# A retention layer's sample rows: value rows copied to all partitions by DMA, and group norm, transposes and state products in another order

## The chip, the cores and the metric

The kernel runs on the 8 cores of one Trainium2 chip. Each core has its own copy of the program; nothing is exchanged between cores. The metric is the device time of the slowest core in microseconds (us); the median of three runs is what is compared.

The engines of a core are named as the profile names them: PE multiplies matrices (PEld is its weight load), DVE and ACT work on rows elementwise, POOL is the general engine, SP mostly issues DMAs. Each runs its own list of instructions in order and waits on semaphores.

## What is computed

One inference step of two decoder layers: a retention mixer, a gated FFN, a short convolution mixer, another gated FFN. A prompt of 528 tokens and 8 decoding samples are processed; each core takes 66 prompt positions (with 6 ahead of them for the convolutions) and one sample, 73 rows in all, and one row more (row 73) for the sample's values. What matters here is the end of the retention mixer:

```python
scores = einsum('bhnd,bhmd->bhnm', q, k) * decay_mask
inner  = einsum('bhnm,bhme->bhne', scores, v)
cross  = einsum('bhnd,bhde->bhne', q, s_prev) * cross_decay
s_new  = exp(log_gamma * L) * s_prev + einsum('bhmd,bhme->bhde', k * k_decay, v)
o = (o - mean(o)) * rsqrt(var(o) + GN_EPS)          # per head
m = (silu(g) * o) @ w_out
```

For the sample (one token) `s_new` of a head is the old state, 256 x 512, times gamma, plus the outer product of the sample's key and value rows.

## The kernel before

Matmuls are in fp32 precision by splitting: a weight panel of 128 x 1024 fp32 (512 KB) is loaded by SP into one of 34 slots, ACT writes its high part (`hi`, `w_hi`), DVE the low part (`lo`, `w_lo`), and PE multiplies high by high, high by low and low by high. `panel_used` counts the panels that PE is done with. It frees the slot for the next load, which SP issues in a fixed order, and the high part's buffer for ACT.

The program is written out by hand for each engine, so the order of the text is the order of work. The stage in question comes after `values(7)`, the last product with the value weights:

- PE adds the product of the sample's query rows (`q_sample`) with the old states to each head's output: four heads, two fp32 matmuls each (L681), which the trace shows as sixteen instructions. Each head raises `v_acc`.
- ACT copies a head's output from PSUM to `o_rows` (`o_copy`), takes the square root of the group's variance (`group_root`, for which a table is loaded the first time), and scales the gate rows (`gate_scale`). DVE takes the statistics of a head (`group_stats`), the reciprocal (`group_rstd`) and the product of normalised rows and gate (`group_norm`, into `gate_rows`).
- PE transposes a head's gated rows (`transpose_z`, L692); ACT writes the high part (`zr_hi_head`), DVE the low part (`zr_lo_head`).
- The sample's value row is row 73 of `o_rows`. To have it in all partitions, PE multiplies `sample_select` (`SEL`, zero but for row 73) with `o_rows` (`sample_rows`, L687), one head at a time, into the PSUM banks of `VB_BANK`. `SEL` also carries the sample's squared inverse norm and the key scale.
- DVE adds key times value row to a state in place (`new_state`, L1329), and ACT sends the state out (`send_state`), which frees its slot.
- PE multiplies with the 16 panels of the output projection, W_O to W_O+15 (`down`, `down_last`; L476 to L478). The last four are taken half by half: after the first half DVE adds to `x_own` (`x_half`, L1363), PE transposes, and the FFN's rows follow (`h_full`, `h_hi`, `h_lo`).

DVE's list after the group norm reads: low part of heads 0 and 1, new states 0 and 1, two `lo`, new state 2, two `lo`, low part of head 2, new state 3, four `lo`, low part of head 3, four `lo` (two of them for the FFN), `x_half`.

`PTH` is a buffer for the transposed scores, used up to the value products. `KS` holds the sample's key columns, `RP` the prompt's state on its way out, from PSUM bank 4.

Of the kernel before, what the change touches and what calls it, by code (L numbers as in the profile page):

```python
# [62 lines left out]
VB_BANK = (5, 6, 7, 4)  # L63
# [97 lines left out]
def build(nc, io):  # L161
# [8 lines left out]
    with ctx:  # L170
# [29 lines left out]
        with ExitStack() as ret:  # L200
            PTH = sb("scores_t_hi", [P, 5, PT_W], F32R, ret)
# [41 lines left out]
        with ExitStack() as s:  # L243
# [33 lines left out]
        v_acc, o_copied, sel_step, vb_done, s_scaled, s_new = (  # L277
            sem("v_acc"), sem("o_copied"), sem("sel_step"), sem("vb_done"), sem("s_scaled"), sem("s_new"))
# [118 lines left out]
        def _(sp):  # L397
# [56 lines left out]
            for w in range(W_O, W_ALL):  # L454
                load(w)
                if RING["w", w][2] == ("w", W_FFN[1]):
                    sp.dma_start(GB[0:NQP, :], io["last_gain"].partition_broadcast(NQP)).then_inc(gb_in, 16)
# [11 lines left out]
        def _(pe):  # L469
# [207 lines left out]
            pe.wait_ge(qs_ready, 1)  # L677
            for h in range(HEADS):
# [5 lines left out]
            def sample_rows(h):  # L684

                pe.wait_ge(o_copied, h + 1)
                pe.matmul(PS[:, VB_BANK[h], :], SEL[0:NQ, :], O[0:NQ, h, :], start=True, stop=True).then_inc(vb_done, 1)  # L687
# [8 lines left out]
            sample_rows(0)  # L696
            pe.wait_ge(o_copied, 3)
            transpose_z(0)
            sample_rows(1)
            pe.wait_ge(o_copied, 4)  # L700
            transpose_z(1)
            sample_rows(2)
            pe.wait_ge(rp_ready, 1)
            sample_rows(3)
            for k in range(16 - LAST):
                if k in (4, 8):
# [4 lines left out]
                down(W_O + k, ZRH, ZRL, k, 0)  # L711
            down_last(W_O + 16 - LAST, ZRH, ZRL, 16 - LAST, zr_lo, HEADS - 1, 4, 0, 1)
# [83 lines left out]
        def _(act):  # L796
# [19 lines left out]
            def root(norm, n):  # L816

                act.wait_ge(x_squared, norm + 1)
                act.wait_ge(table_loaded, 1 if norm < 4 else 2)
# [137 lines left out]
            def zr_hi_head(h):  # L957
                act.wait_ge(zr_t, h + 1)
                fn(ZRH[:, 4 * h:4 * h + 4, :], cols(2 + h % 2, 4, NQ), ACT.Copy).then_inc(zr_hi, 1)
# [4 lines left out]

            o_copy(0)
            fn(RP[:], PS[:, 4, :], ACT.Copy).then_inc(rp_ready, 1)
# [720 lines left out]
```

## Time and profile before

| | us |
|---|---|
| median of 3 runs | 447.81 (447.22 to 448.69) |
| the profiled execution | 446.31 |
| its span, slowest core (core 0) | 444.3 |
| spans of the eight cores | 442.3 to 444.3 |
| granted TensorE clock, mean of a core | 0.991 to 0.998 |

The span is from the first to the last instruction of the core; the execution's own time is 2.0 us longer. Busy time of an engine is summed over its instructions, and matmuls are pipelined, so an instruction's printed duration is longer than its distance from the next. In the timelines a row's first number is its start, the second how long it (or a group of like instructions) lasted; in brackets stands how long the engine was idle before it, and what ended that.

### The profile page before, as it was taken

The page shows a single profiled execution, that of the slowest core. Times are in us where ns is not written, and L with a number is a line of the kernel's source. Part 1 is how long each engine was busy: PE and PEld are TensorE (multiplying, and loading weights), DVE is VectorE, ACT ScalarE, POOL GpSimd, SP SyncE. Part 2 cuts the span into 40 slices and gives each one's busy share as a digit, 9 for nine tenths or more (in the row PEclk, how much of TensorE's full clock was granted, in tenths as well). Part 3 has the DMA queues.
Part 4 walks back from the last instruction along what each step waited for, and adds up shares of the span by engine and source line. Part 5 has one row for each costly group of instructions (what it writes and reads, how often), then busy time and mean ns, then how long its engine had stood idle before and what let it go on. Part 6 is the DMA issues. An engine that isn't in the chain of part 4 may idle for free.

```text
span 444.3 us, 5963 instructions; the slowest of 8 cores (442.3 to 444.3 us)
## 1 busy us (share of the span) xinstructions
PE 422.3 (95%) x2073; PEld 281.8 (63%) x2073; DVE 362.2 (82%) x527; ACT 328.9 (74%) x474; POOL 30.4 (7%) x55
## 2 busy tenths in 40 slices
PE   5998999998999999989999999899999999999983
PEld 4998986666778646556656666446654665566651
DVE  3552889979766579889899999589996988999983
ACT  4423947658666677589989999589665798999971
POOL 1020233000112100000000000100020000000010
PEclk9999999999999999999999999999999999999998
DMA  7999999999995637999999999999999999999921
GB/s 188 305 334 257 347 333 332 344 313 341 326 333 205 184 125 204 353 299 336 336 331 329 323 341 328 321 331 342 318 343 320 347 323 308 326 344 339 315 110 28
DMA packets 37474, 131.74 MB, mean 296 GB/s; under 512 B 4850, under 2 KB 5186, under 8 KB 37236
## 3 DMA queue, kind: packets, MB, share of 16 engines
q1 hardware_dynamic: 36338, 128.57, 89.3%
q10 hardware_dynamic: 1106, 2.79, 1.6%
q8 instruction: 16, 0.26, 0.2%
q14 instruction: 14, 0.11, 0.1%
HBM read 128.58 MB, written 2.76 MB: 296 GB/s over the span
## 4 chain that ended last, share of the span: by engine, by line
PE 55%; DVE 21%; ACT 11%; DMA 6%; issue 3%; SPq 3%; ACTq 0%
PE ps L476 13%; PE ps L478 13%; PE ps L477 13%; DVE w_lo_keys L1135 8%; DVE w_lo L1135 7%; DMA w_raw<-in_w_ret 6%; ACT w_hi L810 5%; PE ps L560 4%; ACT w_hi_more L810 2%; DVE conv_sum L1398 2%; PE ps L600 2%; PE ps L516 2%; PE ps L681 2%; PE ps L650 1%; PE ps L652 1%
## 5 line engine op out<-in xcount | busy, mean ns | idle before, releaser
L1135 DVE TENSOR_TENSOR w_lo<-w_raw,w_hi 128x1024 fp32r<-128x1024 f32 x99 | 120.8, 1245 | 26.3 <-ACT w_hi L810 25.6
L810 ACT ACTIVATE w_hi<-w_raw 128x1024 fp32r<-128x1024 f32 x99 | 102.2, 1052 | 37.9 <-DMA w_raw<-in_w_ret 19.9
L476 PE MATMUL ps<-w_hi,h_hi 128*73 128x512 f32 (+1 forms) x196 | 78.3, 399 | 1.5 <-DVE w_lo L1135 1.1
L477 PE MATMUL ps<-w_hi,h_lo 128*73 128x512 f32 (+1 forms) x196 | 77.2, 394 | 0.0
L1135 DVE TENSOR_TENSOR w_lo_keys<-w_raw_keys,w_hi 128x1024 fp32r<-128x1024 f32 x57 | 68.2, 1219 | 10.6 <-ACT w_hi L810 10.6
L810 ACT ACTIVATE w_hi<-w_raw_keys 128x1024 fp32r<-128x1024 f32 x57 | 58.8, 1050 | 13.2 <-PE ps L478 13.2
L478 PE MATMUL ps<-w_lo,h_hi 128*73 128x512 f32 (+1 forms) x144 | 56.7, 394 | 0.0
L476 PEld LDWEIGHTS ps<-w_hi,h_hi 128*73 128x73 f32 (+1 forms) x196 | 27.9, 143 | 20.7 <-issue 3.2
L478 PE MATMUL ps<-w_lo_keys,h_hi 128*73 128x512 f32 (+1 forms) x102 | 40.2, 394 | 0.0
L477 PEld LDWEIGHTS ps<-w_hi,h_lo 128*73 128x73 f32 (+1 forms) x196 | 28.0, 143 | 15.7
L1135 DVE TENSOR_TENSOR w_lo<-w_raw,w_hi_more 128x1024 fp32r<-128x1024 f32 x29 | 34.8, 1220 | 2.7 <-ACT w_hi_more L810 2.6
L560 PE MATMUL ps<-x_all_hi,w_hi 128*128 128x266 f32 x128 | 27.6, 298 | 5.2 <-DVE w_lo L1161 3.1
L810 ACT ACTIVATE w_hi_more<-w_raw 128x1024 fp32r<-128x1024 f32 x29 | 29.8, 1045 | 0.0
L478 PEld LDWEIGHTS ps<-w_lo,h_hi 128*73 128x73 f32 (+1 forms) x144 | 20.6, 143 | 12.8
L476 PE MATMUL ps<-w_hi,z_hi 128*73 128x512 f32 x62 | 25.8, 416 | 2.9 <-DVE w_lo L1135 1.9
L476 PE MATMUL ps<-w_hi_more,h_hi 128*73 128x512 f32 x68 | 27.0, 397 | 0.4 <-DVE w_lo_keys L1135 0.3
L560 PE MATMUL ps<-x_all_lo,w_hi 128*128 128x266 f32 x128 | 27.1, 293 | 0.0
L560 PE MATMUL ps<-x_all_hi,w_lo 128*128 128x266 f32 x128 | 26.9, 293 | 0.0
L477 PE MATMUL ps<-w_hi_more,h_lo 128*73 128x512 f32 x68 | 26.8, 394 | 0.0
L1135 DVE TENSOR_TENSOR w_lo_keys<-w_raw_keys,w_hi_more 128x1024 fp32r<-128x1024 f32 x20 | 24.2, 1220 | 1.6 <-ACT w_hi_more L810 1.6
L560 PEld LDWEIGHTS ps<-x_all_hi,w_hi 128*128 128x128 f32 x128 | 20.9, 198 | 6.1 <-DVE w_lo L1161 3.5
L477 PE MATMUL ps<-w_hi,z_lo 128*73 128x512 f32 x62 | 24.3, 392 | 0.0
(200 smaller groups left out, 782.1 us busy)
## 6 DMA issues: line engine op xcount, KB each, us to landing
w_raw<-in_w_all SPq DMA_DIRECT2D x84, 512.0 KB, 18.9
w_raw_keys<-in_w_all SPq DMA_DIRECT2D x60, 512.0 KB, 18.7
w_raw<-in_w_ret SPq DMA_DIRECT2D x46, 512.0 KB, 18.7
w_raw_more<-in_w_all SPq DMA_DIRECT2D x20, 512.0 KB, 19.5
w_raw_keys<-in_w_ret SPq DMA_DIRECT2D x17, 512.0 KB, 16.8
x_tokens<-in_x_tokens SPq DMA_DIRECT2D x1, 2560.0 KB, 22.8
w_raw<-in_x_feat SPq DMA_DIRECT2D x8, 266.0 KB, 8.1
w_raw_keys<-in_states SPq DMA_DIRECT2D x3, 512.0 KB, 18.8
```

The source lines that it names most:

```text
L476: pe.matmul(out, xh, wh, start=first, stop=False)
L477: pe.matmul(out, xl, wh, start=False, stop=False)
L478: return pe.matmul(out, xh, wl, start=False, stop=last)
L516: done = pe.matmul(PS[0:NT, bank + c, :], AC[:, (CHUNKS - 1) % 2, 2 + kk % 2, :], raw(w + kk)[:, 512 * c:512 * c + 512], start=False, stop ...
L560: done = pe.matmul(PS[:, 4 * (h % 2) + 2 * e + half, 0:TH], a, b[:, k, half * TH:(half + 1) * TH], start=k == 0 and n == 0, stop=k == KD - ...
L600: done = pe.matmul(PS[0:NQ, bank + half, 0:TH], QT[:, 2 * h + e, :], KR[:, 2 * h + e, half * TH:(half + 1) * TH], start=e == 0, stop=e == 1)
L650: pe.matmul(out, hi_part, PTH[:, j, :], start=j == 0, stop=False)
L652: pe.matmul(out, hi_part, PTL[:, j, :], start=False, stop=False)
L681: done = pe.matmul(PS[0:NQ, h, :], QS[:, 2 * h + e, :], state(h)[:, DV * e:DV * e + DV], start=False, stop=e == 1)
L810: fn(split(w)[0], raw(w), ACT.Copy).then_inc(hi_ready, 1)
L1135: tt(split(w)[1], raw(w), split(w)[0].bitcast(F32), ALU.subtract).then_inc(lo_ready, 1)
L1398: stt(a, UPC[:, j, n:NT + n], c[:, 2 + n, j:j + 1], a, ALU.mult, ALU.add).then_inc(conv_step, 1)
```

## The change

The value rows no longer pass through PE. SP copies row 73 of each head of `o_rows` to the 128 partitions of a new buffer, `VB` (`sample_values`), with one DMA a head, as soon as ACT has copied that head; `VB` and a filler take the place of `PTH` in SBUF. The factor that `SEL` carried is spread by one matmul of one column, and DVE multiplies it into `KS`. `new_state` waits for the DMA of its head and for the head's state product.

The order moves too. The state product of head 3 comes after the transposes of head 0; the transposes of head 1 come behind the second panel of the output projection. Transposes use PSUM banks 6 and 7. ACT loads the table for the square root ahead of the first copy, takes the high part of head 0 before the second gate is scaled, and copies and sends the prompt's state later.

```diff
         with ExitStack() as ret:
-            PTH = sb("scores_t_hi", [P, 5, PT_W], F32R, ret)
+            with ExitStack() as s:
+                PTH = sb("scores_t_hi", [P, 5, PT_W], F32R, s)
+            VB = sb("sample_values", [P, HEADS, DV], F32, ret)
+            sb("scores_t_rest", [P, 5 * PT_W - HEADS * DV], F32, ret)
...
             for w in range(W_O, W_ALL):
+                if RING["w", w][2] == ("w", W_O):
+                    for h in range(HEADS):
+                        sp.wait_ge(o_copied, h + 1)
+                        sp.dma_start(VB[:, h, :], O[NT:NQ, h:h + 1, :].broadcast_to([1, P, DV])).then_inc(vb_in[h], 16)
                 load(w)
...
-            pe.wait_ge(qs_ready, 1)
-            for h in range(HEADS):
+            def state_products(h):
                 pe.wait_ge(s_scaled, h + 1)
...
             def transpose_z(h):
                 pe.wait_ge(z_rows, h + 1)
                 for n in range(4):
-                    done = pe.transpose(PS[:, 2 + h % 2, n * NQ:(n + 1) * NQ], G[0:NQ, h, n * P:(n + 1) * P], IDENT[0:NQ, 0:NQ])
+                    done = pe.transpose(PS[:, 6 + h % 2, n * NQ:(n + 1) * NQ], G[0:NQ, h, n * P:(n + 1) * P], IDENT[0:NQ, 0:NQ])
                 done.then_inc(zr_t, 1)
 
             pe.wait_ge(sel_step, 1)
-            sample_rows(0)
-            pe.wait_ge(o_copied, 3)
-            transpose_z(0)
-            sample_rows(1)
-            pe.wait_ge(o_copied, 4)
-            transpose_z(1)
-            sample_rows(2)
-            pe.wait_ge(rp_ready, 1)
-            sample_rows(3)
+            pe.matmul(PS[:, 5, 0:1], SEL[0:NQ, :], IDENT[0:NQ, NT:NQ], start=True, stop=True).then_inc(r_spread, 1)
+            pe.wait_ge(qs_ready, 1)
+            for h in range(HEADS):
+                if h == 3:
+                    transpose_z(0)
+                state_products(h)
+            pe.wait_ge(o_copied, 2)
             for k in range(16 - LAST):
+                if k == 2:
+                    transpose_z(1)
...
+            fn(RMS[:], EPST[:], ACT.Sqrt).then_inc(table_loaded, 1)
             o_copy(0)
-            fn(RP[:], PS[:, 4, :], ACT.Copy).then_inc(rp_ready, 1)
             group_root(0)
             o_copy(1)
             gate_scale(0)
-            act.wait_ge(rp_ready, 1)
-            act.dma_start(io["ret_p"], RP[:]).then_inc(sent, 16)
             group_root(1)
             o_copy(2)
+            zr_hi_head(0)
             gate_scale(1)
             group_root(2)
             o_copy(3)
             gate_scale(2)
             group_root(3)
-            zr_hi_head(0)
+            fn(RP[:], PS[:, 4, :], ACT.Copy).then_inc(rp_ready, 1)
             gate_scale(3)
             zr_hi_head(1)
+            act.wait_ge(rp_ready, 1)
+            act.dma_start(io["ret_p"], RP[:]).then_inc(sent, 16)
...
             lo_while(W_V + 2 * KD - 2, 2)
+            dve.wait_ge(ks_kept, 1)
+            dve.wait_ge(r_spread, 1)
+            ts(KS[:], KS[:], PS[:, 5, 0:1], None, ALU.mult).then_inc(ks_scaled, 1)
...
             def new_state(h):
 
-                dve.wait_ge(vb_done, h + 1)
-                dve.wait_ge(s_scaled, h + 1)
-                if h == 0:
-                    dve.wait_ge(ks_kept, 1)
+                dve.wait_ge(vb_in[h], 16)
+                dve.wait_ge(v_acc, h + 1)
+                dve.wait_ge(ks_scaled, 1)
                 for e in range(2):
                     s = state(h)[:, DV * e:DV * e + DV]
-                    stt(s, PS[:, VB_BANK[h], :], KS[:, 2 * h + e:2 * h + e + 1], s, ALU.mult, ALU.add).then_inc(s_new, 1)
+                    stt(s, VB[:, h, :], KS[:, 2 * h + e:2 * h + e + 1], s, ALU.mult, ALU.add).then_inc(s_new, 1)
...
             group_stats(2)
+            zr_lo_head(0)
             group_norm(1)
             group_rstd(2)
             group_stats(3)
             group_norm(2)
             group_rstd(3)
-            zr_lo_head(0)
             group_norm(3)
```

SP's queue of the changed kernel around the four copies (`w_raw` and `w_raw_keys` are slots for weight panels; in brackets what an issue waits for):

```order
L423 DMA w_raw<-in_w_ret 128x1024 [waits panel_used] x6
L423 DMA w_raw<-in_w_all 128x1024 [waits panel_used] x9
L461 DMA sample_values<-o_rows 128x1x512 [waits o_copied] x4
L423 DMA w_raw_keys<-in_w_all 128x1024 [waits panel_used]
L423 DMA w_raw<-in_w_all 128x1024 [waits panel_used]
```

The row of the four copies is new; the rows around it follow each other directly in the kernel before.

DVE's list from the low part of head 1 on, the kernel before:

```order
L1318 TENSOR_TENSOR ret_z_lo<-ps,ret_z_hi 128x296 [waits zr_hi]
L1329 SCALAR_TENSOR_TENSOR w_raw<-ps,k_sample,w_raw 128x512 [waits ks_kept,s_scaled,vb_done]
L1329 SCALAR_TENSOR_TENSOR w_raw<-ps,k_sample,w_raw 128x512
L1329 SCALAR_TENSOR_TENSOR w_raw_keys<-ps,k_sample,w_raw_keys 128x512 [waits s_scaled,vb_done]
L1329 SCALAR_TENSOR_TENSOR w_raw_keys<-ps,k_sample,w_raw_keys 128x512
L1135 TENSOR_TENSOR w_lo_keys<-w_raw_keys,w_hi 128x1024 [waits hi_ready] x2
```

The same place in the changed kernel:

```order
L1324 TENSOR_TENSOR ret_z_lo<-ps,ret_z_hi 128x296 [waits zr_hi]
L1334 SCALAR_TENSOR_TENSOR w_raw<-sample_values,k_sample,w_raw 128x512 [waits ks_scaled,v_acc,vb_in0]
L1334 SCALAR_TENSOR_TENSOR w_raw<-sample_values,k_sample,w_raw 128x512
L1334 SCALAR_TENSOR_TENSOR w_raw_keys<-sample_values,k_sample,w_raw_keys 128x512 [waits ks_scaled,v_acc,vb_in1]
L1334 SCALAR_TENSOR_TENSOR w_raw_keys<-sample_values,k_sample,w_raw_keys 128x512
L1138 TENSOR_TENSOR w_lo_keys<-w_raw_keys,w_hi 128x1024 [waits hi_ready] x2
```

The order is the same; the new states read SBUF instead of PSUM and wait for a DMA (`vb_in`) instead of a matmul (`vb_done`).

PE's list of the changed kernel, from the end of the value products to the first panel of the output projection:

```order
L697 MATMUL ps<-ident,sample_select 128x1 [waits sel_step]
L687 MATMUL ps<-w_raw,q_sample 74x512 [waits s_scaled,qs_ready]
L687 MATMUL ps<-w_raw,q_sample 74x512
L687 MATMUL ps<-w_raw_keys,q_sample 74x512 [waits s_scaled]
L687 MATMUL ps<-w_raw_keys,q_sample 74x512
L687 MATMUL ps<-w_raw_keys,q_sample 74x512 [waits s_scaled]
L687 MATMUL ps<-w_raw_keys,q_sample 74x512
L693 MATMUL ps<-ident,gate_rows 128x74 [waits z_rows]
L693 MATMUL ps<-ident,gate_rows 128x74 x3
L687 MATMUL ps<-w_raw_keys,q_sample 74x512 [waits s_scaled]
L687 MATMUL ps<-w_raw_keys,q_sample 74x512
L483 MATMUL ps<-w_hi,ret_z_hi 73x512 [waits lo_ready,zr_lo,o_copied]
```

Before, all eight state products come first, then the four `sample_rows` with the transposes of heads 0 and 1 between them. Now only the transposes of head 0 stand there, ahead of the last state product.

## Rows read from the trace of the kernel before

**Rows 1.** The page, engines: busy us, share of the span, instructions.

```profile
PE 422.3 (95%) x2073; PEld 281.8 (63%) x2073; DVE 362.2 (82%) x527; ACT 328.9 (74%) x474; POOL 30.4 (7%) x55
```

**Rows 2.** Chain that ended last, 154 to 166 us: start, length, engine, tile, line.

```profile
154.82 6.87 PE ps L681 x16
161.69 0.86 PE ps L687 x2
...
162.80 0.91 PE ps L687 x2
...
163.97 1.76 PE ps L687 x4
```

**Rows 3.** Timeline of DVE, 159 to 187 us: start, length, instruction, idle before.

```profile
159.29 0.16 DVE L1308 RECIPROCAL group_rstd<-group_rstd 74x1 f32<-74x1 f32 x1 [1.19 <-ACT group_rstd L951]
...
160.59 0.72 DVE L1314 SCALAR_TENSOR_TENSOR gate_rows<-o_rows,group_mean_var,gate_rows 74x512 f32<-74x512 f32 x1
...
166.33 0.46 DVE L1318 TENSOR_TENSOR ret_z_lo<-ps,ret_z_hi 128x296 fp32r<-128x296 f32 x1
166.71 1.40 DVE L1329 SCALAR_TENSOR_TENSOR w_raw<-ps,k_sample,w_raw 128x512 f32<-128x512 f32 x2
...
175.57 1.40 DVE L1329 SCALAR_TENSOR_TENSOR w_raw_keys<-ps,k_sample,w_raw_keys 128x512 f32<-128x512 f32 x2
...
186.35 0.68 DVE L1363 TENSOR_TENSOR x_own<-x_own,ps 73x512 f32<-73x512 f32 x1
```

**Rows 4.** Timeline of PE: kernel's start, output projection, and the last panels.

```profile
9.12 0.81 PE L560 MATMUL ps<-x_all_hi,w_hi 128*128 128x266 f32 x2 [3.10 <-DVE w_lo L1161]
9.73 0.65 PE L560 MATMUL ps<-x_all_lo,w_hi 128*128 128x266 f32 x2
...
14.30 0.41 PE L560 MATMUL ps<-x_all_hi,w_hi 128*128 128x266 f32 x2
...
165.35 0.62 PE L476 MATMUL ps<-w_hi,ret_z_hi 128*73 128x512 f32 x1
...
185.28 0.40 PE L478 MATMUL ps<-w_lo,ret_z_hi 128*73 128x512 f32 x1
...
432.67 1.88 PE L516 MATMUL ps<-w_raw,conv_sum 128*73 128x512 f32 x4
```

**Rows 5.** Timeline of ACT, 154 to 162 us.

```profile
154.92 1.06 ACT L810 ACTIVATE w_hi<-w_raw_keys 128x1024 fp32r<-128x1024 f32 x1 [0.33 <-PE ps L478]
156.57 0.59 ACT L947 ACTIVATE o_rows<-ps 74x512 f32<-74x512 f32 x1 [0.60 <-PE ps L681]
...
157.67 1.28 ACT L951 ACT_TABLE_LOAD   x1
158.96 0.29 ACT L951 ACTIVATE group_rstd<-group_mean_var,eps 74x1 f32<-74x1 f32 x1
159.16 0.57 ACT L947 ACTIVATE o_rows<-ps 74x512 f32<-74x512 f32 x1
...
160.71 0.29 ACT L951 ACTIVATE group_rstd<-group_mean_var,eps 74x1 f32<-74x1 f32 x1 [0.36 <-DVE group_mean_var L1304]
...
161.41 0.72 ACT L955 ACTIVATE gate_rows<-gate_rows,group_rstd 74x512 f32<-74x512 f32 x1
```

**Rows 6.** Stretches: engines' busy us, then granted clock, DMA share, GB/s.

```profile
159.00:160.00 1.00, 1.00 (x4) 0.39 (x3) 0.39 (x2) 1.00 (x3) 0.00 (x0) 1.00 0.15 61
160.00:161.00 1.00, 1.00 (x3) 0.29 (x2) 0.97 (x3) 0.64 (x3) 0.00 (x0) 1.00 0.62 242
...
420.00:440.00 20.00, 16.31 (x68) 8.62 (x66) 13.90 (x26) 11.58 (x23) 1.95 (x4) 1.00 0.27 96
...
442.50:443.00 0.50, 0.00 (x0) 0.00 (x0) 0.00 (x0) 0.00 (x0) 0.00 (x0) 0.50 0.98 213
```

**Rows 7.** Timeline of SP's queue: DMA issues, start and length.

```profile
167.16 0.33 SPq L420 DMA_DIRECT2D w_raw_keys<-in_w_all  x1
...
407.22 2.44 SPq L420 DMA_DIRECT2D w_raw<-in_w_all  x2
```

More of the change, by code:

```diff
@@ L62 @@
 T_BANK = (7, 1, 0, 2, 3)
-VB_BANK = (5, 6, 7, 4)
 W_SC = N_RET + FFN_PANELS
@@ L275, in build @@
         a_done, a_hi, a_lo, a_sample = sem("a_done"), sem("a_hi"), sem("a_lo"), sem("a_sample")
-        v_acc, o_copied, sel_step, vb_done, s_scaled, s_new = (
-            sem("v_acc"), sem("o_copied"), sem("sel_step"), sem("vb_done"), sem("s_scaled"), sem("s_new"))
+        v_acc, o_copied, sel_step, r_spread, ks_scaled, s_scaled, s_new = (
+            sem("v_acc"), sem("o_copied"), sem("sel_step"), sem("r_spread"), sem("ks_scaled"), sem("s_scaled"), sem("s_new"))
+        vb_in = [sem(f"vb_in{h}") for h in range(HEADS)]
         rp_ready, gn_step, g_root, g_rstd, g_scaled = sem("rp_ready"), sem("gn_step"), sem("g_root"), sem("g_rstd"), sem("g_scaled")
@@ L682, in _ @@
                 done.then_inc(v_acc, 1)
-            def sample_rows(h):
-                pe.wait_ge(o_copied, h + 1)
-                pe.matmul(PS[:, VB_BANK[h], :], SEL[0:NQ, :], O[0:NQ, h, :], start=True, stop=True).then_inc(vb_done, 1)
             def transpose_z(h):
@@ L711, in _ @@
                 down(W_O + k, ZRH, ZRL, k, 0)
+            pe.wait_ge(rp_ready, 1)
             down_last(W_O + 16 - LAST, ZRH, ZRL, 16 - LAST, zr_lo, HEADS - 1, 4, 0, 1)
@@ L818, in root @@
                 act.wait_ge(x_squared, norm + 1)
-                act.wait_ge(table_loaded, 1 if norm < 4 else 2)
+                act.wait_ge(table_loaded, 1 if norm == 0 else 2 if norm < 4 else 3)
                 fn(RMS[0:n, :], SUMSQ[0:n, :], ACT.Sqrt, scale=1.0 / D, bias=EPST[0:n, :]).then_inc(x_root, 1)
@@ L958, in zr_hi_head @@
                 act.wait_ge(zr_t, h + 1)
-                fn(ZRH[:, 4 * h:4 * h + 4, :], cols(2 + h % 2, 4, NQ), ACT.Copy).then_inc(zr_hi, 1)
+                fn(ZRH[:, 4 * h:4 * h + 4, :], cols(6 + h % 2, 4, NQ), ACT.Copy).then_inc(zr_hi, 1)
             def send_state(h):
@@ L1317, in zr_lo_head @@
                 dve.wait_ge(zr_hi, h + 1)
-                tt(ZRL[:, 4 * h:4 * h + 4, :], cols(2 + h % 2, 4, NQ), ZRH[:, 4 * h:4 * h + 4, :].bitcast(F32),
+                tt(ZRL[:, 4 * h:4 * h + 4, :], cols(6 + h % 2, 4, NQ), ZRH[:, 4 * h:4 * h + 4, :].bitcast(F32),
                    ALU.subtract).then_inc(zr_lo, 1)
             def new_state(h):
-                dve.wait_ge(vb_done, h + 1)
-                dve.wait_ge(s_scaled, h + 1)
-                if h == 0:
-                    dve.wait_ge(ks_kept, 1)
+                dve.wait_ge(vb_in[h], 16)
+                dve.wait_ge(v_acc, h + 1)
+                dve.wait_ge(ks_scaled, 1)
                 for e in range(2):
                     s = state(h)[:, DV * e:DV * e + DV]
-                    stt(s, PS[:, VB_BANK[h], :], KS[:, 2 * h + e:2 * h + e + 1], s, ALU.mult, ALU.add).then_inc(s_new, 1)
+                    stt(s, VB[:, h, :], KS[:, 2 * h + e:2 * h + e + 1], s, ALU.mult, ALU.add).then_inc(s_new, 1)
             group_stats(0)
```

## The prediction

> **What bounds the kernel now.** I read the page's engine shares first [rows 1]: PE is busy for 95% of the span, DVE 82%, ACT 74%, so an average decides nothing and the stage must be looked at. The change touches one stage, from the end of the value products (154.7 us) to the first residual addition (186.35 us); everything after it starts from there. The chain of waits comes next [rows 2]: up to 165.7 us it lies on PE, first the sixteen state-product instructions (6.87 us), then the eight instructions of the four sample-row broadcasts (0.86 + 0.91 + 1.76 = 3.53 us) with the transposes between them. After that the timeline of DVE has to be read, not the shares [rows 3]: from `ret_z_lo` at 166.33 us to `x_own` at 186.35 us every row begins before the row ahead of it has run out. Those 20.0 us are one unbroken string: the low part of head 1, four `new_state` pairs (1.40 us as the first row prints it), twelve `lo`, two more low parts. The addition to `x_own` waits for PE's first half too, but PE issues that half's last matmul at 185.28 us [rows 4], so the addition waits for DVE's own queue. The end of this stage is thus where DVE's string begins, plus 20.0 us, plus whatever new wait is put into the string. From 186.35 on the serial chain `x_own`, transposes, `h_full`, `h_hi`, `h_lo` leads into the first FFN, and a delay there is carried to the end: the list of waits from there to the last output names PE, ACT and DVE waiting for one another, and no transfer.
>
> **What the change takes away and adds, off DMA.** On PE the four broadcasts go (3.53 us) and one SEL matmul of one column comes; it is not in the trace, at least nothing and at most one pass of a 512-column broadcast (0.44 us, half of the 0.86 us pair); I take 0.2. The products of heads 0 to 2 then end near 154.7 + 0.2 + 5.2 = 160.1, head 0's transposes wait for `gate_rows` (160.59 + 0.72 = 161.3) [rows 3], head 3 follows (1.72 us), and the output projection starts at 163.4 instead of 165.35 [rows 4]: 2.0 us earlier on PE. The added product KS times one PSUM column on DVE is an 8-element operation; the 74x1 reciprocal costs 0.16 us, and DVE waits 1.19 us ahead of the first one [rows 3], so it costs nothing; without that cover it would cost some 0.2.
>
> On ACT the Sqrt table load (1.28 us) is moved ahead of the first copy of `o_rows`. ACT is free at 154.92 + 1.06 = 155.98 [rows 5], so load and dummy Sqrt (158.96 to 159.16, 0.2 until the next can start) end at 157.5, and the first copy starts then, not at 156.57. From a copy to its head's Sqrt it is 1.55 us (159.16 to 160.71), which gives 159.0 against 158.96 before [rows 5]. The load is only moved. Next, `zr_hi` of head 0 now stands between the third copy and `gate_scale(1)`, and waits for transposes that end near 161.8: `gate_scale(1)` starts at 162.25 instead of 161.41, and 0.8 us is passed on to heads 2 and 3; the moved copy of the prompt state lies in the cover of DVE's work on head 2, and its DMA goes out after `zr_hi(1)`, ahead of nothing that waits for it in this stage. DVE reaches `zr_lo(1)` at about 167.3, 0.9 us after 166.33. The output projection's transposes of head 1, now behind its second panel (163.4 + 2.8 = 166.2, plus 0.5 us to reach ACT), give the same instant. So the 2.0 us that PE gains end in front of DVE's string, which begins 0.9 us later.
>
> **The copies.** Four DMAs each write 128 rows of 2 KB (256 KB), all read from row 73 of one head of `o_rows`, one partition. SP issues them as the heads arrive (from 158.1 us); DMA works off earlier weight loads until its share falls to 0.15 between 159 and 160 [rows 6], so the first starts at about 159.2. The trace has no DMA that reads one partition. The nearest rows are two stores with rows of the same 2 KB. The store of the prompt state from 128 partitions moves 242 GB/s at a DMA share of 0.62, 390 GB/s for busy engines. The store of y (two DMAs from 64 partitions, nine rows more behind each) moves 213 GB/s at a share of 0.98 [rows 6]: the engines are busy and move half as much. I read that as a rate that comes with the partitions read.
>
> Ends for a copy: at 390 GB/s, 0.67 us. At one partition's share of y's rate (213/64 = 3.3 GB/s), 79 us; but an engine that is busy with 2-KB rows, one partition's row at a time, moved 390/16 = 24.4 GB/s in the prompt-state store, so one partition can supply that much, and 79 us falls out: 10.7 us is the far end I keep as usual price. I take the row that showed the limit: 64 partitions are eight sixteenths of the 128, 213/8 = 26.6 GB/s for one sixteenth, hence 262144 / 26.6e3 = **9.85 us a copy**, one behind the other because they share the source: landings at 169.1, 178.9, 188.8 and 198.6 (an estimate from those two stores).
>
> The Trainium skill ("SBUF — State Buffer", section "Door 1: The DMA port swizzle") says that a DMA's bandwidth follows the number of SBUF ports its partitions reach, and that partitions 0 to 3, on one port, were measured at 27.6 GB/s. By it a copy would take 9.5 us and the last would land at 197.2. The y row agrees with it; no run shown here reads one partition.
>
> Who waits: DVE, with all that stands behind `new_state` in its queue. Head 0: 169.1 instead of 167.7. Head 1: 178.9, and behind it the `lo` of panels W_O+6 and +7, which PE needs for its seventh panel; PE stops at about 172. Head 2: 188.8, behind it two `lo` and `zr_lo(2)`, which PE needs for its ninth. Head 3: 198.6, and from head 3's `new_state` to `x_own` the string is as before, 186.35 - 175.57 = 10.78 us. `x_own` starts at 198.6 + 10.8 = 209.4, **23.0 us late**. PE is idle up to 9 us at a time; at the kernel's start, after 3.10 us idle, its matmul pairs took 0.65 us and later 0.41 [rows 4]. Four or five us at such a pace from 201.1 (the first `lo` behind head 3) still end PE's first half by 208.9, under DVE, so I add nothing; the price if it misses is up to 3 us.
>
> SP's weight loads stand behind the copies: they resume at 198.6 rather than 167.2 [rows 7], 31.4 us late where the computation is 23.0 late. The last loads are issued by 409.7, DMA's share of 0.27 between 420 and 440 us puts their end near 425.4, and the last panel is first multiplied at 432.67 [rows 4, 6, 7]: 7.3 us of cover for 8.4, and DMA's own gaps ahead of 171 us fall away. I add nothing; the bound is +2.
>
> The sum against the profiled run: 446.3 + 23.0 = 469.3 us (span 444.3, and 2.0 around it). The median of the three runs shown is 447.8, 1.5 above; the forecast is made for it: **470.8 us**.
>
> **Rivals.** *Quick copies, no net change.* If the repeated row comes at anything up to 4.3 us a copy (61 GB/s), no `new_state` waits: head 3's copy, the fourth, has until 176.5 (159.2 + 4 x 4.3 = 176.4). Then only the 0.9 us above remains: 448.7. For it: in the prompt-state store nothing binds at 390. Against it: y's engines at 0.98 busy for half the rate.
>
> *Quick copies, and the matmuls' time arrives.* The faster side. It needs the same quick copies and DVE's string to start before 166.33. That happens if ACT gets past `zr_hi(0)` early, say because the table load runs under ACT's wait for PE ahead of 154.92. Then the stage ends up to 2.0 us earlier: 445.8. Against it: the load stands behind that `hi` in ACT's order, and the transposes of head 1 behind two panels.
>
> *One partition at half of that rate.* Sixteen engines on one partition may get less than one engine moves alone. At 13.3 GB/s (half of 26.6) a copy takes 19.7 us, the last lands at 238.0, `x_own` starts at 248.8, 62.5 late: 510. The engine's 24.4 GB/s from one row at a time speaks against it.
>
> **How the numbers follow.** Copies bound by their one source partition, 6 to 17 us each: 0.78. Quick copies with no net change: 0.10. Quick copies and a gain: 0.07. Half rate or worse: 0.05. The forecast's own ends are 5.9 us a copy (last landing 182.8, `x_own` 193.6, +7.2, 455) and 17.2 us (last landing 228.0, `x_own` 238.8, +52.4, 500); with them goes a small part of the half-rate case, so 455 to 500 holds 0.8. About 0.3% (1.3 us) is what a measurement of this kernel can tell from no change. The gain case and a little of the quick case are faster (0.08), most of the quick case is the same (0.07), all else is slower (0.85).
>
> **What would show it.** Right: `sample_values` DMAs of some 10 us each on SP's queue with the weight loads silent behind them; DVE idle ahead of L1334 in three gaps of 8 to 10 us, put down to those DMAs; PE idle in the same stretch, waiting for `w_lo`; `x_own` near 209. The sub-step on PE is right if the output projection begins near 163.4, that on ACT if the first copy of `o_rows` begins near 157.5. Wrong: copies that land within 4 us, with DVE's string unbroken from 167; then the time lies between 445.8 and 448.7, and the step that failed is the price of reading one partition.

## The result, and the profile after

The changed kernel takes **477.0 us** (median of 4 runs, 476.32 to 477.98) against 448.17 (447.22 to 448.69) for the kernel before, a ratio of **1.0637, interval 1.0601 to 1.0673**. The forecast was 470.8 us, with a range of 455 to 500. The profiled execution took 477.98 us, with a span of 476.2 on core 7, its slowest; the rows below are of that core.

(In some executions part of the cores show a lower mean granted clock than the others and take longer; for e6, e7, e8 and e11, where these had 0.90 to 0.93, I give the cores at 0.96 or above, or the executions in which all cores are alike.)

The page's engine shares answer [rows 1], and two of its rows in 40 slices (11.9 us each) show where to look:

```profile
PE 425.4 (89%) x2067; PEld 282.1 (59%) x2067; DVE 363.2 (76%) x528; ACT 329.4 (69%) x475; POOL 30.0 (6%) x55
...
PEclk8999999999999986589999999999999999999997
...
GB/s 208 302 327 290 318 333 329 329 322 326 335 273 179 109 28 49 201 281 300 320 341 338 299 330 334 340 309 333 338 330 315 332 337 317 320 339 320 325 73 26
```

Every engine is busy for about as long as before; what is new is a hole. In slices 15 and 16 (167 to 190 us) DMA moves 28 and 49 GB/s, and PE's granted clock falls. The timeline of DVE in that place (start, length, instruction, idle before and what ended it) answers [rows 3]:

```profile
166.62 0.46 DVE L1324 TENSOR_TENSOR ret_z_lo<-ps,ret_z_hi 128x296 fp32r<-128x296 f32 x1
169.68 1.42 DVE L1334 SCALAR_TENSOR_TENSOR w_raw<-sample_values,k_sample,w_raw 128x512 f32<-128x512 f32 x2 [2.60 <-DMA sample_values<-o_rows]
179.31 1.41 DVE L1334 SCALAR_TENSOR_TENSOR w_raw_keys<-sample_values,k_sample,w_raw_keys 128x512 f32<-128x512 f32 x2 [8.21 <-DMA sample_values<-o_rows]
...
197.04 1.41 DVE L1334 SCALAR_TENSOR_TENSOR w_raw_keys<-sample_values,k_sample,w_raw_keys 128x512 f32<-128x512 f32 x2 [14.05 <-DMA sample_values<-o_rows]
...
201.02 1.41 DVE L1334 SCALAR_TENSOR_TENSOR w_raw_keys<-sample_values,k_sample,w_raw_keys 128x512 f32<-128x512 f32 x2
...
212.27 0.68 DVE L1368 TENSOR_TENSOR x_own<-x_own,ps 73x512 f32<-73x512 f32 x1 [0.39 <-PE ps L485]
```

The unbroken string is broken three times, for 24.86 us in all, each time by a copy. The stretches (engines' busy us, then granted clock, DMA share, GB/s; as [rows 6]) give the copies' rate:

```profile
165.00:170.00 5.00, 5.00 (x29) 3.25 (x28) 1.61 (x5) 4.90 (x7) 0.00 (x0) 1.00 0.87 26
...
180.00:185.00 5.00, 3.00 (x7) 1.77 (x8) 2.99 (x4) 0.00 (x0) 0.00 (x0) 0.50 0.96 54
...
195.00:200.00 5.00, 0.00 (x0) 0.00 (x0) 2.96 (x4) 0.00 (x0) 0.00 (x0) 0.50 0.89 236
200.00:205.00 5.00, 3.84 (x9) 2.25 (x10) 5.00 (x7) 0.91 (x1) 0.00 (x0) 0.50 1.02 382
```

DMA's 16 engines are busy (0.87) and move 26 GB/s. From 178 us on the store of the prompt's state (128 rows of 2 KB, on ACT's queue) runs beside the copies, and both together get 54; the first rows of a new state (4 KB each) follow from 189.6. Weights flow again from 197. SP's queue says why (as [rows 7]):

```profile
157.35 18.03 SPq L461 DMA_DIRECT2D sample_values<-o_rows  x4
175.42 14.46 SPq L423 DMA_DIRECT2D w_raw_keys<-in_w_all  x1
189.93 7.99 SPq L423 DMA_DIRECT2D w_raw<-in_w_all  x1
197.97 2.46 SPq L423 DMA_DIRECT2D w_raw_keys<-in_w_all  x2
```

The issue of one weight load takes 14.46 us, where it took 0.33 in [rows 7]: the engine stands in the instruction. I read this as a queue that takes no more until copies ahead of it are through. The same happens to ACT, whose timeline also holds the moved table load and the issue of the prompt's store (as [rows 5]):

```profile
154.27 1.06 ACT L812 ACTIVATE w_hi<-w_raw_keys 128x1024 fp32r<-128x1024 f32 x1 [0.32 <-PE ps L485]
155.34 1.28 ACT L967 ACT_TABLE_LOAD   x1
...
156.75 0.57 ACT L949 ACTIVATE o_rows<-ps 74x512 f32<-74x512 f32 x1
158.29 0.29 ACT L953 ACTIVATE group_rstd<-group_mean_var,eps 74x1 f32<-74x1 f32 x1 [0.97 <-DVE group_mean_var L1310]
...
165.97 0.36 ACTq L984 DMA_DIRECT2D out_ret_p<-prompt_state  x1
...
171.13 4.27 ACTq L965 DMA_DIRECT2D out_ret_s<-w_raw  x1
...
180.75 9.42 ACTq L965 DMA_DIRECT2D out_ret_s<-w_raw_keys  x1
```

And on PE the output projection starts at 162.32 us (as [rows 4]):

```profile
160.69 0.48 PE L693 MATMUL ps<-ident,gate_rows 74*128 74x74 f32 x4 [1.19 <-DVE gate_rows L1320]
161.00 1.88 PE L687 MATMUL ps<-w_raw_keys,q_sample 128*74 128x512 f32 x4
162.32 0.79 PE L483 MATMUL ps<-w_hi,ret_z_hi 128*73 128x512 f32 x1
```

To compare executions whose early parts differ by up to a few us, I cut each core's span at two instructions: the first state product on PE and the first addition to `x_own` on DVE. Means over the eight cores of each profiled execution, in us (e1 to e13 are the experiments below; there is no e5):

| kernel | first product to output projection | first product to `x_own` | `x_own` to end |
|---|---|---|---|
| before | 10.69 | 31.68 | 258.0 |
| after | 8.17 | 58.0 | 261.8 (258.4 to 263.9) |
| e1, wide source | 8.17 | 32.52 | 258.0 |
| e2, four neighbours | 8.18 | 58.6 | 258.1 |
| e3, four far apart | 8.17 | 32.7 | 258.4 |
| e4, two stages | 8.18 | 33.5 | 258.1 |
| e6, copies only | 10.78 | 58.1 (4 cores) | 258.2 (4 cores) |
| e7, unused copies | 10.69 | 47.5 | 277.8 (all at clock 0.92) |
| e8, own queue | 8.17 | 65.1 | 258.2 |
| e9, GpSimd states | 8.17 | 32.83 | 258.7 |
| e10, late states | 8.17 | 29.98 | 261.1 (259.0 to 264.2) |
| e11, unused, stores off ACT | 10.69 | 31.68 | 283.2 (4 cores) |
| e12, two DMAs a head | 8.17 | 32.5 | 258.6 |
| e13, heads 0 and 1 first | 8.17 | 29.86 | 259.0 |

The change costs 26.3 us up to `x_own` and 3.7 behind it, 30.0 as a mean over the cores; the medians of the slowest core are 28.8 apart. Each core's `x_own`-to-end of before lies within 258.0 to 258.3, so about a microsecond can be told apart in the last column.

### The profile page after: what moved, and what is told of

Its sections match the earlier page's. It is cut to its first block, busy times and chain, and to the rows that moved or that the text cites. A ratio compares the mean times of both kernels' runs of the same rounds, so it can differ in the third digit from the quotient of the medians.

```text
span 476.2 us, 5954 instructions; the slowest of 8 cores (470.4 to 476.2 us)
## 1 busy us (share of the span) xinstructions
PE 425.4 (89%) x2067; PEld 282.1 (59%) x2067; DVE 363.2 (76%) x528; ACT 329.4 (69%) x475; POOL 30.0 (6%) x55
## 4 chain that ended last, share of the span: by engine, by line
PE 52%; DMA 18%; DVE 14%; ACT 11%; issue 3%; SPq 1%; ACTq 0%; DVEq 0%
PE ps L483 12%; PE ps L484 11%; PE ps L485 11%; PE ps L567 9%; DMA sample_values<-o_rows 8%; DVE w_lo L1138 5%; ACT w_hi L812 5%; DMA w_raw<-in_w_all 4%; DVE w_lo_keys L1138 4%; DMA w_raw_more<-in_w_all 4%; DMA w_raw<-in_w_ret 2%; ACT w_hi_more L812 2%; PE ps L523 2%; DVE conv_sum L1403 2%; PE ps L607 2%
## 5 line engine op out<-in xcount | busy, mean ns | idle before, releaser
L812 ACT ACTIVATE w_hi<-w_raw_keys 128x1024 fp32r<-128x1024 f32 x57 | 58.6, 1050 | 13.8 <-PE ps L485 10.6
L483 PE MATMUL ps<-w_hi,ret_z_hi 128*73 128x512 f32 x32 | 15.1, 472 | 24.3 <-DVE ret_z_lo L1324 14.0
L485 PEld LDWEIGHTS ps<-w_lo,h_hi 128*73 128x73 f32 (+1 forms) x144 | 20.6, 143 | 12.8
```

The costliest lines, as they stand in the source:

```text
L483: pe.matmul(out, xh, wh, start=first, stop=False)
L485: return pe.matmul(out, xh, wl, start=False, stop=last)
L812: fn(split(w)[0], raw(w), ACT.Copy).then_inc(hi_ready, 1)
```

## The experiments

Where an edit needs other buffers moved in SBUF, that part is left out below.

The theory: a copy is limited to some 26 GB/s by its one source partition, and that rate is paid twice, by DVE, which waits for the copies, and by the weight loads behind them. Rivals: something else makes the copies slow (SBUF to SBUF, the repeated row, the queue); or the new order of the other work costs.

### e1: the same copies from 128 partitions

```diff
-sp.dma_start(VB[:, h, :], O[NT:NQ, h:h + 1, :].broadcast_to([1, P, DV])).then_inc(vb_in[h], 16)
+sp.dma_start(VB[:, h, :], HF[:].rearrange("p k n -> p (k n)")[:, 0:DV]).then_inc(vb_in[h], 16)
```

> The four copies stay where they are, on the same queue, with the same size (256 KB, 128 rows of 2 KB) and the same waits, but each row is read from its own partition (of h_full), not all from row 73 of o_rows; the new states therefore hold other numbers. If the one source partition is what limits a copy, DMA moves these at the rate of the prompt-state store (some 390 GB/s, 0.7 us each), no new_state waits for a copy, DVE's string starts near 167 and x_own near 187: 447 to 449 us. If the limit is in the copy from SBUF to SBUF, in its rows or in the queue, it stays at 26 GB/s and the time at 477. If the new order of the other work costs something by itself, the copies are quick and the time is still above 450.

Measured: 446.95 us, **1.003 times** the kernel before beside it (interval 1.0007 to 1.0052). The list of its DMA issues (KB each, median us to landing) has the copies:

```profile
sample_values<-h_full SPq DMA_DIRECT2D x4, 256.0 KB, 2.3
```

And on DVE's timeline head 0's pair follows the low part of head 1 at once:

```profile
166.12 0.46 DVE L1324 TENSOR_TENSOR ret_z_lo<-ps,ret_z_hi 128x296 fp32r<-128x296 f32 x1
166.49 1.40 DVE L1334 SCALAR_TENSOR_TENSOR w_raw<-sample_values,k_sample,w_raw 128x512 f32<-128x512 f32 x2
```

Same size, same queue, same waits: a copy lands in 2.3 us, nothing waits for it, and all of the loss but 0.3% is gone. That rules out SBUF to SBUF, the queue and the order as its cause. What is left of the new order is 0.84 us up to `x_own` (32.52 against 31.68); the prediction had 0.9.

### e2 and e3: four neighbouring partitions, four far apart

The edit of e2; e3 has (8, 28, 72, 92) in its place. `new_state` then waits for 64, four DMAs, in place of 16.

```diff
-sp.dma_start(VB[:, h, :], O[NT:NQ, h:h + 1, :].broadcast_to([1, P, DV])).then_inc(vb_in[h], 16)
+for n, r in enumerate((72, 73, 74, 75)):
+    sp.dma_start(VB[32 * n:32 * n + 32, h, :], HF[r:r + 1].rearrange("p k n -> p (k n)")[:, 0:DV].rearrange(
+        "p (a c) -> p a c", a=1).broadcast_to([1, 32, DV])).then_inc(vb_in[h], 16)
```

> Each copy is cut into four DMAs of 32 rows, read from the four neighbouring partitions 72 to 75 (of h_full, so the new states hold other numbers), one partition for each DMA. If the limit is the single partition, four of them give four times 26.6 GB/s, 2.5 us a copy, no stall, about 449 us. If the limit is shared by neighbours, the rate stays at 26 to 27 GB/s, copies land 10 us apart and the time is about 477. By the Trainium skill (SBUF — State Buffer, section Door 1: The DMA port swizzle) the four lie on one port, which means 477.

> The same four DMAs of 32 rows for each copy, but read from partitions 8, 28, 72 and 92 (of h_full, so the new states hold other numbers). If what matters is how far apart the source partitions lie, the copies run at four times 26.6 = 106 GB/s, 2.5 us each, no new_state waits and the time is about 449 us. If it is the form of the DMA (every row of a DMA from one and the same address), the rate stays near 26 GB/s and the time near 477. The Trainium skill (SBUF — State Buffer, section Door 1: The DMA port swizzle) puts these four partitions on four ports, which means the first.

Measured: e2 472.83 us, e3 447.88 (one execution each, before 445.52). A stretch of e2 while only copies run (columns as above):

```profile
165.00:170.00 5.00, 5.00 (x29) 3.23 (x28) 1.30 (x3) 4.91 (x7) 0.00 (x0) 1.00 0.86 26
```

And two of e3:

```profile
160.00:162.00 2.00, 1.86 (x9) 0.90 (x9) 1.69 (x6) 1.47 (x4) 0.00 (x0) 1.00 0.93 101
162.00:164.00 2.00, 2.00 (x9) 1.14 (x8) 1.50 (x5) 1.27 (x3) 0.00 (x0) 1.00 0.92 97
```

Four neighbours share what one of them has, 26 GB/s; four far apart get nearly four times that. So the limit belongs to a group of partitions, not to a partition, nor to the form of the DMA, which is the same in both. (One execution of each carries this; the two rates are far enough apart for it. Which partitions make up a group these two runs don't show.) The Trainium skill ("SBUF — State Buffer", section "Door 1: The DMA port swizzle") puts 72 to 75 on one port of 16 and 8, 28, 72 and 92 on four; both runs agree with it, and its 27.6 GB/s for one port lies near the 26.6 that [rows 6] had led to.

### e4: the row spread in two stages

```diff
-sp.dma_start(VB[:, h, :], O[NT:NQ, h:h + 1, :].broadcast_to([1, P, DV])).then_inc(vb_in[h], 16)
+sp.dma_start(VB[0:P:4, h, :], O[NT:NQ, h:h + 1, :].broadcast_to([1, 32, DV])).then_inc(vb_first[h], 16)
...
+sp.wait_ge(vb_first[h], 16)
+for n in range(1, 4):
+    sp.dma_start(VB[n:P:4, h, :], VB[0:P:4, h, :]).then_inc(vb_in[h], 16)
```

The first stages of heads 0, 1 and 2 are issued ahead of head 0's second, and `new_state` waits for 48, the three DMAs of the second.

> The sample's own row again, in two stages: one DMA copies it to every fourth partition (32 rows, 64 KB), then three DMAs copy those 32 rows to the partitions beside them (192 KB from sources spread over all partitions). The one-partition theory prices the first stage at 64 KB / 26.6 GB/s = 2.5 us a head and the second at some 0.5 us; with about 2 us for each DMA to land, heads arrive near 164, 167, 170 and 173, ahead of their new_state (167.7, 169, 172 and 176.5). No stall on DVE, SP is held until about 173 instead of 167: 447.5 to 449.5 us. If each DMA's own latency on the queue, not the rate, makes the copies slow, eight stages one behind the other cost as much as four copies and the time stays above 465.

Measured: 447.88 us, 1.0051 (1.0031 to 1.0072). The copy that the change wanted is to be had for 0.5% instead of 6.4%. One wait is left, for head 2 (of core 0):

```profile
172.95 1.42 DVE L1340 SCALAR_TENSOR_TENSOR w_raw_keys<-sample_values,k_sample,w_raw_keys 128x512 f32<-128x512 f32 x2 [1.02 <-DMA sample_values<-sample_values]
```

### e6: the copies without the new order

The kernel before, with the copies and the KS product of the change and without the four broadcast matmuls; group norm, transposes, table load and prompt state stay as they were.

> The order of the kernel before on PE, ACT and DVE (group norm, transposes, table load, prompt state), with only the copies of the change: four DMAs from row 73, KS scaled on DVE, no broadcast matmuls. If the copies alone make the loss, new_state of heads 1 to 3 waits as in the changed kernel and the time is 475 to 479 us. If the new order has a part of it, the time lies clearly below 475 (a share of several us) or, where the new order helps, above 479.

Measured: 473.2 us in the one execution with an even clock, 445.24 before: +28.0, as the full change (1.0637 times 445.24 is 473.6). Up to `x_own` it is 58.1 on the four cores with a clock of 0.96 to 0.97. So the copies make the loss up to `x_own` without the new order. The 3.7 us behind it don't show on these four cores (258.2); what makes them this run doesn't tell.

### e7 and e11: the copies with nobody waiting for them

Here the kernel before keeps its matmuls and its waits. The copies go into a buffer that is not read; SP issues them ahead of the weight loads, as in the change. In e11 GpSimd issues the state stores instead of ACT.

```diff
 for w in range(W_O, W_ALL):
+    if RING["w", w][2] == ("w", W_O):
+        for h in range(HEADS):
+            sp.wait_ge(o_copied, h + 1)
...
+            sp.dma_start(VB[:, h % 3, :], O[NT:NQ, h:h + 1, :].broadcast_to([1, P, DV])).then_inc(vb_in[h % 3], 16)
     load(w)
```

The further edit of e11, on ACT and on GpSimd:

```diff
-send_state(0)
...
+for h in range(HEADS):
+    pool.wait_ge(s_new, 2 * h + 2)
+    pool.dma_start(io["ret_s"][h], state(h)).then_inc(state_sent[h], 16)
```

> The kernel before, its broadcast matmuls and its waits kept, plus the same four copies from row 73 on SP's queue ahead of the weight loads, into a buffer that nothing reads (head 3's copy takes head 0's place after that has landed). DVE therefore waits for no copy, and only the weight loads behind are late. If the wait of new_state is the whole cost, the time stays at that of the kernel before, 447 to 450 us. If late weight loads have a cost of their own, as the prediction's cover of 7.3 us against 31.4 us says where the computation isn't delayed, the time is 12 to 24 us above it.

Measured for e7: 480.0 us, 1.0788 (1.0762 to 1.0814), though DVE waits for no copy. Part of that is the low clock; in the executions where some cores keep 0.97, these cores take 466.7 to 468.8 us against some 443 before, **about 25 more**, where the change costs 30.0. `x_own` comes 15.8 us late, which the expectation didn't have. ACT's timeline shows why (core 1):

```profile
173.39 9.00 ACTq L976 DMA_DIRECT2D out_ret_s<-w_raw_keys  x1
182.50 1.06 ACT L823 ACTIVATE w_hi<-w_raw 128x1024 fp32r<-128x1024 f32 x1 [8.07 <-PE ps L491]
182.63 12.68 ACTq L976 DMA_DIRECT2D out_ret_s<-w_raw_keys  x1
...
195.41 1.06 ACT L823 ACTIVATE w_hi<-w_raw 128x1024 fp32r<-128x1024 f32 x1 [10.61 <-issue]
```

ACT stands in the issue of a state store while the DMA engines work through copies, and the `hi` behind it come late. That was a reading, and e11 tests it.

> The kernel before with the same four copies that nothing reads, as before, but its four state stores are issued by GpSimd and not by ACT. In the run with the unused copies ACT stood still in those stores' issue instructions for 9.0 and 12.7 us while the DMA queues were full of copies, and x_own came 15.8 us late. If those blocked instructions are the cause, the stretch from the first state product to x_own returns to 31.7 to 33 us, and what is left is the cost of the late weight loads alone: 31.4 us late against a cover of 7.3, some 20 to 25 us after x_own, in all 466 to 471 us. If x_own was late for want of weights already, the stretch stays near 47 us.

Measured for e11: 481.19 us, 1.0777 (1.0754 to 1.08). The stretch to `x_own` is 31.68 us, exactly that of before: the blocked issues on ACT were the cause. But the time is no better: the four cores at 0.97 to 0.98 take 467.2 to 469.2 us, much as such cores did in e7, and now all of the loss lies behind `x_own`, where they need 283.2 us, **25.2 us** more than 258.0. The list of waits of such a core (core 3; us in total, times, longest) has waits for weights that the kernel before doesn't have; the two largest:

```profile
ACT w_hi L826 <- DMA w_raw<-in_w_all: 9.0, 10, 4.7
ACT w_hi L826 <- DMA w_raw_keys<-in_w_all: 8.7, 9, 2.6
```

GpSimd issues the stores of heads 1 and 2 only at 197.2 and 207.4 us, and these hold buffers that the next loads need: on core 3 SP stands still for 6.2, 7.6 and 7.8 us until the stores of heads 1, 2 and 3 land, at 207.1, 216.3 and 226.0. The DMA engines have loads in hand meanwhile (share 0.93 or more in every 6 us from 198 to 240), but their rate falls to 274 and 279 GB/s in two of these stretches, so a small part of the 25.2 us may be the stores'. So the late weights alone cost nearly as much as DVE's waits alone. In the changed kernel both run side by side, and the loss is 28.8, not their sum.

### e8: the copies on a queue of their own

```diff
-sp.wait_ge(o_copied, h + 1)
-sp.dma_start(VB[:, h, :], O[NT:NQ, h:h + 1, :].broadcast_to([1, P, DV])).then_inc(vb_in[h], 16)
+pool.wait_ge(o_copied, h + 1)
+pool.dma_start(VB[:, h, :], O[NT:NQ, h:h + 1, :].broadcast_to([1, P, DV])).then_inc(vb_in[h], 16)
```

> The changed kernel with the four copies issued by GpSimd, on a queue of their own, so that SP's weight loads no longer stand behind them. If the rate of one source partition is what DVE waits for, its three waits stay and x_own starts near 210 as before; the weight loads share the engines with the copies (beside the state stores they still moved 26 GB/s), so that only the few us lost after x_own come back: 470 to 476 us. If it was the place in SP's queue, the waits shrink and the time falls below 460.

Measured: 479.15 and 479.96 us in the two executions with an even clock, some 34 above the kernel before beside it (445.24), where the change is 28.8 above its own. The part behind `x_own` is healed (258.2), but `x_own` is 33.4 us late. GpSimd's timeline has the copies' issues:

```profile
158.75 0.69 POOL L382 DMA_DIRECT2D sample_values<-o_rows  x1 [11.75 <-ACT o_rows L948]
170.58 0.55 POOL L382 DMA_DIRECT2D sample_values<-o_rows  x1 [11.14 <-issue]
183.01 0.54 POOL L382 DMA_DIRECT2D sample_values<-o_rows  x1 [11.88 <-issue]
```

Each waits until the one before is through (they land at 170.3, 182.7 and 196.0 us), and beside the weight loads the pairs of `new_state` start 12.4 to 13.3 us apart, some 21 GB/s a copy. Another queue moves the cost from the weight loads to DVE's waits, and adds to it.

### e9, e10, e12, e13: is there something to win

With the value rows in SBUF, two of DVE's four `new_state` pairs can leave the string that sets `x_own`. e9 gives heads 2 and 3 to GpSimd; e10 puts them into the gaps of the following norm on DVE (the edit below, where `late` is one half of `new_state`), with their stores behind it; both use e4's copies. e12 makes one DMA of a head's second stage (the first stage then fills partitions 0 to 31, the second copies these to the rest) and lets the first weight loads pass ahead of the last two heads; e13 also takes heads 0 and 1 through both stages first.

```diff
-new_state(2)
...
 x_half(norm, 0, w - 1, bank)
+late(2, (0,))
 h_gain(norm, 0, 6, NT)
+late(2, (1,))
 h_lo_half(norm, 0, NT)
 x_half(norm, 1, w - 1, bank)
+late(3, (0,))
 h_gain(norm, 1, 7, NT)
+late(3, (1,))
```

> The two-stage copies, and the new states of heads 2 and 3 (a multiplication and an addition for each half) on GpSimd, which also issues their stores; possible since the value rows lie in SBUF. DVE's string loses two pairs of 1.40 us. If that string is what sets x_own, and PE, which starts the output projection 2.5 us earlier relative to its state products, follows, x_own comes 2 to 2.5 us earlier than with the two-stage copies alone, and the time is 0.2 to 0.5% below the kernel before. If GpSimd slows DVE in SBUF or late stores hold up weight loads, it is 0.3% or more above.

> The two-stage copies, with the new states of heads 2 and 3 moved on DVE from its string to the four places in the following norm where it waits 0.5 to 0.7 us for PE or ACT, and their stores moved behind that on ACT; nothing runs on GpSimd beside DVE. If DVE's string is what sets x_own, it loses 2 x 1.40 us and the wait for head 2's copy, so the stretch from the first state product to x_own is 29.5 to 30.5 us (31.68 in the kernel before, 32.5 with quick copies), the norm gets 0.3 to 0.6 longer, and the time is 0.1 to 0.4% below the kernel before. If PE's own work sets x_own by then, the stretch stays above 31 us and nothing is gained; if the two state buffers that come free 10 us later hold up weight loads, the part after x_own (258.1) gets longer by a microsecond or more.

e9: 449.06 us, 1.0086 (1.0065 to 1.0106). DVE's string has two pairs less, and yet `x_own` comes 1.15 us later than before. Four `lo` that took 4.62 us take 6.26 while GpSimd works:

```profile
173.68 6.26 DVE L1162 TENSOR_TENSOR w_lo<-w_raw,w_hi 128x1024 fp32r<-128x1024 f32 x4
...
180.24 5.82 DVE L1162 TENSOR_TENSOR w_lo<-w_raw,w_hi 128x1024 fp32r<-128x1024 f32 x4
```

That gives back 2.84 us where 2.80 were saved. The Trainium skill ("SBUF — State Buffer", section "SBUF: two separate sides") says that a DVE instruction with two SBUF inputs and a GpSimd instruction that reads SBUF block one another for the whole instruction. The trace agrees that they hold one another up, but not for the whole instruction: single `lo` took between 1.21 and 2.32 us, and one that lies wholly inside a GpSimd multiplication as the profile draws it (174.94 us, inside 174.82 to 177.50 on core 4; spans on GpSimd are rough) took its usual 1.21; the slow ones lie across the start or end of a GpSimd instruction.

e10: 447.23 us, 1.0026 (1.0015 to 1.0037). `x_own` comes 1.70 us earlier than in the kernel before, so DVE's string was what set it. Behind it 0.9 to 6.1 us are lost: SP reaches its first weight load at 172.64 us (core 4), not at 167 as in [rows 7].

> As the run with the late states, but the second stage of a head's copy is one DMA (32 rows read three times each, 192 KB) instead of three, and the second stages of heads 2 and 3 stand behind the first and the second weight load, not ahead of them. SP is then at its first load near 164 and not near 172. If the 1.0 to 6 us that the run with the late states lost after x_own came from weight loads that start late, that part returns to about 258.5 us, x_own stays 1.7 us earlier than in the kernel before, and the time is 0.1 to 0.4% below it. If it came from the state buffers that come free 10 us later or from the longer norm, it stays at 1.002 to 1.004 times the kernel before.

> As the run with two DMAs a head, but heads 0 and 1, whose new states stand in DVE's string, go through both stages before head 2's and head 3's first stage is issued; the second stages of heads 2 and 3 follow after the second weight load. In that run DVE waited 0.6 and 1.8 us for the copies of heads 0 and 1, and the part after x_own had come back to 258.6 us. If those two waits go, the stretch from the first state product to x_own is 30 to 30.5 us (31.68 in the kernel before), the part after it stays at 258.6, and the time is 0.1 to 0.3% below the kernel before, the first of these versions that is. If SP's wait for the extra landings delays its first weight load to 167 or later, the part after x_own grows again and the time stays above.

e12: 447.31 us, 1.0045 (1.0027 to 1.0062). The part behind `x_own` is back at 258.6, as expected, but the copies of heads 0 and 1 come late for DVE and the 1.7 us are gone. e13 has both, 29.86 and 259.0: 446.57 us, **0.999 (0.9965 to 1.0015)**. It cannot be told from the kernel before. What can be won here is smaller than a microsecond, and no version beats before.

## Why the prediction was right, and where its steps missed

- **The rate of a copy: right.** The estimate was 26.6 GB/s and 9.85 us. Measured are 26 GB/s, and `new_state` of heads 0 and 1 start 9.63 us apart (169.68, 179.31). The reading of the two stores was sound; e2 and e3 add that it's the group of partitions that counts.
- **"Landings at 169.1, 178.9, 188.8 and 198.6": the rate right, the third wrong.** A copy raises its semaphore sixteen times, as parts of it land, and counts as landed with the sixteenth. On core 7 the last parts of heads 0, 1 and 3 land at 169.66, 179.28 and 198.88 us, as said. Of head 2's sixteen, fifteen have landed by 189.05, as said too, and the last at 197.02; on every core it is 7.5 to 8.3 us behind the others. What ran beside it is the prompt's store, issued at 165.97: 120 of its 128 rows take 0.08 us each, as all of them do in the kernel before (0.08 to 0.09), but eight, one in sixteen, take 0.52 to 1.39, mostly 1.08 like a row of the copies, the last from 196.91. In e6, where this store goes out earlier, its eight slow rows lie between 166 and 185 us, and there the last part of head 1's copy is the first that is late (185.8 against 177.5 on core 0); in e8 no row of it is slow, and no part of a copy is late by more than 0.7. The prediction had sent this store out "ahead of nothing that waits for it in this stage"; it held up a sixteenth of head 2's copy. That the eight rows come from the same group of partitions as row 73 would fit e2 and e3, but the trace doesn't name partitions.
- **What that cost.** Head 2's own work, two `lo` and the low part of head 2 (197.04 to 201.02, 4.0 us), then comes behind the last landing and not ahead of it. This is the term that was mis-sized: predicted release of head 3 at 198.6, measured 201.02.
- **"`x_own` 23.0 us late": 26.3.** The 2.4 us above are most of the difference; 0.39 more is PE, whose first half ends after DVE's string (I had added nothing for PE's pace after idle, and kept 3 as bound). The granted clock is 0.50 in 180 to 185 and 195 to 205, that is at the lower of the two levels (1.2 GHz of 2.4), after PE had been idle for 10.25 and 14.03 us.
- **Weight loads "31.4 late, cover 7.3; I add nothing, the bound is +2": missed.** The part behind `x_own` is 3.7 us longer in the mean, from 0.3 on one core to 5.8. The idea of a cover fits e11, where the computation is not late: it loses 25.2 us, and 31.4 - 7.3 is 24.1. But a margin read at the very end of the kernel is no margin for every panel on the way; ACT waits for weights from 338 us on, long before the last panel (rows below). Why some cores lose 5 us and others nothing stays open. Neither the late weights nor the new order does it by itself: e6, with the same copies, lost 0.2 on four cores, and e2, with the new order and copies as slow, 0.1 in the mean of eight. From 200 to 440 us the DMA engines are busy throughout in all three kernels (share 0.97 or more, in stretches of 20 or 50 us), so there is little room to make a late load good.
- **PE "2.0 us earlier", and of no use: right in kind.** The output projection starts 2.5 us earlier relative to the first product (8.17 against 10.69), and `x_own` gains nothing by it, in e1 either.
- **ACT: right.** The first copy of `o_rows` was to start 2.58 us after the `hi` ahead of the table load; it starts 2.48 after (154.27 to 156.75). The Sqrt was to come 4.08 after, it comes 4.02 after.
- **DVE's string "0.9 late": right.** e1 shows it alone: 0.84.
- **The rivals.** Quick copies were to give 448.7, 1.002 times before; e1, which makes them quick, gives 1.003. The gain of 2 us under quick copies didn't come, for the reason given against it. "Half of that rate" fell with the 26 GB/s.
- **The sum.** 23.0 was forecast; 26.3 and 3.7 came, both misses to the same side, and the range held the time because of the ends kept for the unknown rate, not because the small terms were right.
- **A cause told too simply.** The prediction has one chain, from the copies to DVE to `x_own`. e7 and e11 show a second, from the same 39 us of clogged DMA to the weights, that would have cost 25 us without the first, and a third over ACT's stores. Taking away DVE's waits alone leaves 25 of some 30 us (e7).

The rows of the missed weight step, from the list of waits of core 7 behind 205 us (us in total, times, longest):

```profile
ACT w_hi L812 <- DMA w_raw_keys<-in_w_all: 2.9, 2, 2.2
ACT w_hi L812 <- DMA w_raw_more<-in_w_all: 2.5, 3, 1.6
ACT w_hi L812 <- DMA w_raw<-in_w_all: 1.9, 4, 0.7
```

Together these are 7.3 us, and 8.7 with two smaller rows; in the kernel before, ACT waits for no weight load behind `x_own`.

## What to carry to other kernels

Before a DMA replaces a broadcast on an engine, ask how many groups of partitions it reads: from one partition 256 KB cost 9.6 us here, from 128 they landed in 2.3, and spreading the row in two stages brought most of that back. A slow transfer is paid by everything that shares the DMA engines, so put a price on what stands behind it in the queue as well as on who waits for it; such costs may run side by side and hide one another, and only an experiment that takes one away shows the other. And an edit that frees an engine which doesn't set the end of its stage (2.5 us of PE here) is worth nothing until the one that does (DVE's string) is shortened too.

## What the runs showed that I had not expected

- A DMA issue is not always short. Behind the slow copies, issues that take 0.33 to 0.35 us stood for 9.0 and 12.68 us on ACT (e7) and 14.46 on SP (after), and all that is behind them in the engine's order stood too.
- Slow copies hold down other queues: beside them the prompt's store got about 54 - 26 = 28 GB/s, while the 16 engines were 0.96 busy; in the kernel before the same store moved 242. And a store can hold back a copy: eight of its rows kept the last part of head 2's copy for 8 us.
- On GpSimd's queue a 256-KB copy was not issued before the last was through (idle 11.1 to 12.8 us each time, e8).
- The same DVE instruction went from 1.21 us to as much as 2.32 beside GpSimd arithmetic (e9).
